# The order of ScalarE's roots and copies in the first tiles of a gathered expert layer

### Which function is being tuned?

```python
def chunk(xb):                                   # 128 tokens
    q = (xb @ w_query).reshape(B, C, PEER_HEADS, 2, PEER_HALF)
    s = jnp.einsum('bchpd,hpnd->bchpn', q, sub_keys)
    top_s, top_i = lax.top_k(s, PEER_TOPK)       # 16 of 128 keys, two halves
    ...                                          # 16 best of the 256 pairs -> ids
    g = jax.nn.softmax(best_s, axis=-1)
    u = jnp.take(u_tab, ids, axis=0)             # 8 heads x 16 experts a token
    v = jnp.take(v_tab, ids, axis=0)
    h = jnp.einsum('bcd,bced->bce', xb, u)
    a = jax.nn.gelu(h, approximate=False) * g
    return jnp.einsum('bce,bced->bcd', a, v)
```

### What was edited?

On ScalarE, in the first head, the root of tile 3 goes from group 5 to group 4, behind that group's scales and ahead of the copy of tile 2's queries. The copy of tile 2's scores goes from group 4 to group 5, behind its gelu. The copy of tile 3's queries goes behind the scales of group 7, and the copy of tile 3's scores behind the scales of group 8, which is the first group of tile 1. TensorE makes the scores of tile 3 behind row 15 instead of row 13. Groups are counted on through the tiles for this.

```diff
@@ experts, TensorE
-                            if e == 13:
+                            if e == 15:
                                 tile_scores(3)
@@ first_copies, ScalarE
                 if g == 4 and weighed:
+                    root(3)
                     copy_tile_queries(2)
+                if g == 5 and not weighed:
                     copy_tile_scores(2)
-                if g == 5 and not weighed:
-                    root(3)
                     copy_x1T(3)
-                if g == 7 and not weighed:
+                if g == 7 and weighed:
                     copy_tile_queries(3)
-                if g == 7 and weighed:
+                if g == 8 and weighed:
                     copy_tile_scores(3)
@@ gelu_group, ScalarE
                 if first:
-                    first_copies(g, False)
+                    first_copies(t * TOPK // GROUP + g, False)
...
                 if first:
-                    first_copies(g, True)
+                    first_copies(t * TOPK // GROUP + g, True)
@@ experts, ScalarE
-                        gelu_group(h, t, g, before, first and t == 0)
+                        gelu_group(h, t, g, before, first and t * TOPK // GROUP + g <= TOPK // GROUP)
```

### What does the profiler show before the change?

One profiled execution on the slowest core, in us unless ns is written; L12 is line 12 of the kernel. 1 busy time (PEld: TensorE's weight loads), 2 busy tenths in 40 slices (PEclk: granted clock), 3 DMA queues, 4 the chain that ended last, 5 costly groups with the idle time before them and its releaser, 6 DMA issues.

```text
span 1962.4 us, 17936 instructions
## 1 busy us (share of the span) xinstructions
PE 1675.6 (85%) x5216; PEld 911.8 (46%) x5216; DVE 1268.5 (65%) x3064; ACT 493.2 (25%) x1248; POOL 860.9 (44%) x718
## 2 busy tenths in 40 slices
PE   8998999899999699787798788778879878887776
PEld 5766666578888344333233333333323323332222
DVE  8554545533336786776676777677676677777766
ACT  3332414121111322222222222222222222222221
POOL 3333333667784444333443443333344343343341
PEclk9999998999999999999999999899999999999999
DMA  5111111133333999999999999999999999999995
GB/s 209 63 45 53 53 53 43 49 107 113 117 130 145 411 375 423 423 422 423 422 423 423 422 424 423 422 423 423 412 415 424 423 420 423 414 423 420 409 413 231
DMA packets 94252, 603.05 MB, mean 307 GB/s; under 512 B 10720, under 2 KB 12000, under 8 KB 27232
## 3 DMA queue, kind: packets, MB, share of 16 engines
q0 software_dynamic: 73728, 536.90, 65.8%
q1 hardware_dynamic: 20448, 65.27, 9.3%
HBM read 600.04 MB, written 2.10 MB: 307 GB/s over the span
## 4 chain that ended last, share of the span: by engine, by line
DMA 43%; PE 36%; DVE 11%; issue 6%; ACT 2%; POOL 1%; SPq 0%; DVEq 0%; POOLq 0%; ACTq 0%
DMA region_a<-in_uv,ids 28%; PE bank L1051 10%; DMA rows_x<-in_uv,ids 7%; DMA rows_m<-in_uv,ids 7%; PE bank L655 6%; PE bank L656 6%; PE bank L657 6%; DVE region_a L1807 2%; PE bank L1022 2%; ACT region_b L1265 1%; PE bank L753 1%; PE bank L711 1%; PE bank L737 1%; POOL region_a L573 1%; DVE rows_x L1807 1%
## 5 line engine op out<-in xcount | busy, mean ns | idle before, releaser
L1051 PE MATMUL bank<-region_a,region_b 128*128 128x512 f32 x1360 | 651.5, 617 | 143.7 <-ACT region_b L1265 143.6
L573 POOL DMA_INDIRECT region_a<-in_uv,ids x340 | 349.4, 1028 | 523.7 <-PE bank L1051 446.2
L1807 DVE CUSTOM_DVE_ANT_0 region_a<-region_a,oT 128x1024 f32<-128x1024 f32 x340 | 416.4, 1226 | 230.2 <-DMA region_a<-in_uv,ids 229.5
L1051 PEld LDWEIGHTS bank<-region_a,region_b 128*128 128x128 f32 x1360 | 253.6, 195 | 517.0 <-issue 262.9
L1265 ACT ACTIVATE region_b<-const,act_w 128x128 f32<-128x128 f32 x510 | 176.8, 394 | 817.2 <-DVE act_w L1742 817.2
L1051 PE MATMUL bank<-rows_x,region_b 128*128 128x512 f32 x344 | 166.1, 617 | 47.3 <-ACT region_b L1265 47.3
L1051 PE MATMUL bank<-rows_m,region_b 128*128 128x512 f32 x344 | 162.2, 606 | 34.1 <-ACT region_b L1265 33.9
L518 POOL TENSOR_SCALAR w_hi<-region_a 128x1024 fp32r<-128x1024 f32 x63 | 69.5, 1103 | 262.2 <-PE bank L657 218.9
L655 PE MATMUL bank<-xT_hi,w_hi 128*128 128x512 f32 x416 | 172.3, 414 | 7.3 <-DVE xT_lo L1358 6.1
L657 PE MATMUL bank<-xT_hi,w_lo 128*128 128x512 f32 x416 | 166.0, 399 | 0.0
L656 PE MATMUL bank<-xT_lo,w_hi 128*128 128x512 f32 x416 | 165.9, 399 | 0.0
(11 more groups left out here) (242 smaller groups left out, 2110.7 us busy)
## 6 DMA issues: line engine op xcount, KB each, us to landing
region_a<-in_w_mix SPq DMA_DIRECT2D x35, 512.0 KB, 3.2
region_a<-in_w_gate SPq DMA_DIRECT2D x24, 512.0 KB, 5.8
region_b<-in_w_query SPq DMA_DIRECT2D x8, 1024.0 KB, 9.0
region_a<-in_w_out SPq DMA_DIRECT2D x15, 512.0 KB, 3.3
region_b<-in_w_br SPq DMA_DIRECT2D x24, 256.0 KB, 2.6
region_a<-in_uv,ids POOLq DMA_INDIRECT x340, 18.3
region_b<-in_xT SPq DMA_DIRECT2D x8, 256.0 KB, 5.3
region_a<-in_x SPq DMA_DIRECT2D x2, 1024.0 KB, 6.8
```

What stands on the lines that cost most here:

```text
L573: pool.indirect_dma_start(row_slot(n), None, uv_d, bass.IndirectOffsetOnAxis(ap=ids[:, t, e:e + 1], axis=0)).then_inc(row_loaded[n % RING] ...
L1051: mm = pe.matmul(VSUM[t % 2][c][:, :], diag[:, n % RING, :], row_slot(n)[:, D + c * 512:D + (c + 1) * 512], start=(e == 0), stop=(e == TOP ...
L1807: ins = dve.tensor_tensor_reduce(row_slot(n)[:, 0:D], row_slot(n)[:, 0:D], x1[:, t, :], 1.0, 0.0, ALU.mult, ALU.add, hid[:, t, e:e + 1])
```

### How fast was the old version?

| | us |
|---|---|
| median of 3 runs (1960.78 to 1966.58) | 1964.82 |
| the profiled execution, its own time | 1964.4 |
| its span | 1962.4 |
| TensorE busy | 1675.6 (85%) |
| VectorE busy | 1268.5 (65%) |
| GpSimd busy | 860.9 (44%) |
| ScalarE busy | 493.2 (25%) |
| bytes of the gather | 536.9 MB |

### What was predicted before the run?

Gathered-row transfers at 420 GB/s were taken to bound the kernel after matrix work. Starving of 4.9 us less about 0.3 us that remains saves 4.6 us in all, giving 1960.2 us, range 1956.5 to 1964.5 us.

### Did it help?

The kernel needs nearly the same time, 0.25% less.

| | before | after |
|---|---|---|
| median of 20 runs, us | 1966.62 (1960.78 to 1972.35) | 1960.84 (1956.57 to 1968.73) |
| ratio | | 0.9975, 95% interval 0.9964 to 0.9987 |
| the profiled execution, us | 1964.4 | 1956.57 |
| its span, us | 1962.4 | 1954.6 |

The change saves 5.8 us between the medians; the ratio, 0.9975, is a quarter of a per cent, 4.9 us. The two profiled spans differ by more, 7.8 us, but 1.8 us of that lie ahead of the change: the first gathered row is issued at 625.75 us before and at 623.97 us after. So the traces are compared from a common event: the issue of row 20 (rows of head 0 counted from 0, 16 in a tile), the last but one that both kernels issue ahead of the disputed stretch, at 675.15 us before and 672.91 us after. From there to the end of the span the kernel after takes 5.6 us less.

The account below looks back on a forecast made before the run.

Parts of the forecast that it names:

- 0.3 us thought to remain: In the 20 us from 680 us: transfer time still lost to starving after the change, about 0.3 us of 4.9 us.
- the term: Transfers from 680 us: 4.9 us lost to starving, less about 0.3 us that remains, 4.6 us gained in all.
- The root "about 6 us earlier": ScalarE, root of tile 3 behind group 4's scales: input there near 671 us, so it ends about 6 us earlier.
- the scales "about 4 us": Scales of rows 10 and 11, before ending only near 683.6 us: made about 4 us earlier.
- The release of the slot: GpSimd's 9.71 us wait for TensorE: release behind it at about 681 us instead of 688 us.
- The two table loads: ScalarE, with root 3 right behind group 4's scales: two table loads vanish, 1.28 us each.
- The new wait of ScalarE for tile 3's scores: ScalarE may stand some 8 us before copying them; scales of four or more rows exist, so TensorE keeps working.
- The feared loss: Group 8's wait stops gelu and VectorE, third tile's choice comes late: 6 us starving, 1966 us; no separate chance given.

### Why the prediction's size held and what its steps missed

**The cause.** The kernel is bound by the transfers of gathered rows once they begin, at 420 GB/s, and the change saves what they lost by starving in one stretch. (Rows and tiles are counted from 0, so the third tile is tile 2. A row lies in one of 12 slots, so row 22 can be issued only when TensorE has used up row 10. Row 20 is the common event of the traces, issued ahead of the stretch in all kernels. Starving is the transfer time lost against 422 GB/s, summed over windows of 2 us.) Before, the root of the last tile's layer norm stood on ScalarE behind two copies, a table load, a gelu and a second table load; VectorE idled 6.4 us for it, TensorE idled for VectorE, two rows kept their slots, and GpSimd could issue no transfer for 9.7 us. With the root's move alone in the kernel before, the transfers ran at 420 GB/s where they had run at 321, the issue of the third tile's first row (row 32) followed that of row 20 by 34.99 us, exactly as in the changed kernel, against 40.62 before, and the ratio was 0.9981 (0.9966 to 0.9997) against 0.9975 (0.9964 to 0.9987). With everything but the root's move the ratio was 0.9988 (0.9974 to 1.0003) and row 32 came no earlier.

**The size of the gain, 4.6 us forecast, 5.8 us measured between the medians and 4.9 us by the ratio.** The forecast took the lost transfer time from one window of 20 us, 20 x (1 - 321/424) = 4.9 us, less 0.3 us thought to remain. The windows of 2 us over 76 us sum to 5.6 us lost before and none after. The window of 20 us missed a second, shallower hole around the start of the third tile's rows, 44 to 52 us behind row 20's issue (406, 340, 340 and 397 GB/s in four windows of 2 us, about 1 us lost), and nothing remained. By this sum the term was too small by 1.0 us, by the issue of row 96, which came 4.9 us earlier against row 20, only by 0.3. The interval of the ratio is 2.6 to 7.1 us (0.0013 and 0.0036 of 1966.6) and holds all these numbers, so the times don't decide.

**The time, 1960.2 us forecast, 1960.84 measured.** That the two lie so near is partly luck. The forecast started from 1964.82 us, the median of three runs; the median of twenty is 1966.62, 1.8 us more, and the gain between the medians was 1.2 us more than forecast, so the two misses nearly cancel.

**Why not more.** The root came 7.2 us earlier against row 20's issue and row 22 came 6.8 us earlier, but only starved transfers are time, and in the changed kernel none starve. Row 32 itself came 5.6 us earlier. It waits for the end of VectorE's choice, and that end hardly depends on its beginning: with the changed kernel, with the root's move alone, and with the changed kernel making tile 3's scores two rows sooner, the choice began 18.6, 17.4 and 17.7 us behind row 20, and the row numbers were written 34.0 us behind it in all three. In each, VectorE's product of row 24 (2.65, 3.22 and 2.86 us instead of 1.21) ended 1.07 or 1.08 us behind two scalings by GpSimd. The forecast didn't have this wait; the transfers stayed full in spite of it.

**The root "about 6 us earlier", the scales "about 4 us".** Measured 7.2 and 5.0 us. Both were named too small, the first against the forecast's own figures: with the input there near 671 us and the root at 678.03 us, 7 us were to be had. The release of the slot, forecast 7 us earlier, came 6.8 us earlier.

**The step that was left out: TensorE's clock.** The forecast let scales that come 4 us earlier release a slot 7 us earlier and gave no mechanism for the rest. The rows show it: TensorE idled 4.2 us for VectorE, its granted clock then fell to 0.50 (1.2 GHz), and row 10 took 3.78 us. In the changed kernel the clock is 1.00 while row 10 is used, which takes 1.98 us. With the root left late and TensorE given 3.6 us of empty products in that wait, the clock stayed at 1.00, row 10 took 1.98 us, row 22 came 1.8 us earlier, and the starving fell from 5.6 to 3.7 us. So of row 22's 6.8 us about 1.8 are the clock, which the late root brought down, and 5.0 the root's wait itself. That the clock fell behind the idle time and stayed up where that time was filled agrees with the Trainium skill, TensorE: Matmul & The Clock Gate, "What's actually happening", by which the clock depends on how busy the array has lately been and activity lifts it to 2.4 GHz.

**The two table loads.** They vanish as forecast, 1.28 us each. With both saved but the root still behind tile 2's queries and scores, the transfers starved for 1.6 us, so the loads are a part of the way and not the whole cause. The Trainium skill, ScalarE: Activation LUTs, "What ACT_TABLE_LOAD costs", has about 1283 ns for a load, which this trace confirms, and adds a drain of about 1380 ns to every switch. No such drain shows here: in the kernel before a load starts at 675.22 us and the gelu behind it at 676.52 us, 1.30 us for the switch, and the measured number stands.

**The new wait of ScalarE for tile 3's scores.** Forecast as "some 8 us", harmless to TensorE; measured 7.5 us, and TensorE kept working. VectorE idled 1.85 us for the gelu behind it. The feared loss, 6 us of starving from a late choice, didn't come. A price shows where the root stays late: with everything but the root's move, row 22 came 1.5 us earlier and row 32 no earlier. There the choice began 1.2 us later against row 23's issue than before, and the product of row 24 took 2.65 us; with the root's move alone, in the old order of the copies, that product was long too, so only the 1.2 us are put down to the new wait.

### What carries over to other kernels?

Where transfers bound a kernel, look for windows in which their rate falls, and price a reordering by that hole and not by the longest idle time that it removes; sum it in narrow windows, since wide ones hide a second hole. An instruction of 0.2 us whose input is long there can hold three other engines and the transfers when it stands behind copies that wait for another engine: put it where its input becomes ready. Of several edits made together, run the likeliest one alone: here one moved line gave the whole effect that the traces show.

### What did the runs show of the hardware?

An idle time of 4.2 us on TensorE, with 1.3 us more behind the turn of tile 3 (TensorE's transposes of the normed tile, 1.4 us), cost 1.8 us in the next row, which ran at granted clock 0.50. The clock fell late: it was still 1.00 from 679 to 681 us, while the engine idled, and 0.57 from 681 to 683 us, when it worked again. Shorter pauses did it too: with 1.2 us of idle time ahead of the turn and 1.6 us behind it, in the kernel with the root behind tile 2's scores, row 10 took 3.55 us; with 0.7 and 1.6 us, in the kernel with the wait filled, it took 1.98 us.

A VectorE product seems to wait for GpSimd's scalings. The product of row 24 took 1.21 us in the three kernels where it began 0.73 us ahead of GpSimd's two 128x1024 scalings, and 2.65 to 3.22 us in the four where it began from 0.07 us ahead of them to 0.50 us behind; in these four it ended 1.07 or 1.08 us behind the second scaling. The scalings took 2.39 us in the first three and 2.07 or 2.08 us in the four. No run moved the scalings alone, so that the one holds the other is read from this pattern and not tested. Lines of the timelines of VectorE and of GpSimd in the kernel with all but the root moved:

```profile
706.77 2.65 DVE L1807 CUSTOM_DVE_ANT_0 rows_x<-rows_x,oT 128x1024 f32<-128x1024 f32 x1
```

```profile
706.28 2.07 POOL L556 TENSOR_SCALAR region_b<-oT 128x1024 f32<-128x1024 f32 x2
```
